# A mixture-of-experts decoder step: experts that add their rows to the residual in DRAM, instead of a later gather of them

## The chip, the cores and the metric

The kernel runs on one core of a Trainium2 chip. A core has five engines that each follow their own list of instructions and meet at semaphores: TensorE (PE, matmuls and transposes), VectorE (DVE), ScalarE (ACT), GpSimd (POOL) and SyncE (SP, which mainly issues DMA transfers). Sixteen DMA engines move data between DRAM and the core's memory. The metric is the time of one execution in microseconds (us). The kernel before took 2430.75 us, the median of three runs that lie between 2430.59 and 2433.07.

## What is computed

A step of a decoder with two layers. 1024 prompt tokens and 64 sample tokens, 1088 in all, with 1024 features, pass a first layer with a short convolution, then a second one with attention over dilated windows. Either layer ends in a mixture of experts: a router picks one group of four experts and in it two experts per token, and every token receives the sum of two gated expert outputs. In the middle shared keys and values are made from the first layer's result, and at the end the rows are normalised.

```python
def hierarchical_moe(xn, wg, bg, we, be, w1, w3, w2):
    pg = jax.nn.softmax(t @ wg + bg, axis=-1)
    gp, gi = lax.top_k(pg, 1)                               # the group
    le = jnp.take_along_axis(t @ we + be, gi, axis=1)       # the experts of that group
    ev, ei = lax.top_k(jax.nn.softmax(le, axis=-1), 2)
    gate = gp * ev / jnp.sum(ev, axis=-1, keepdims=True)
    expert = gi * EXPERTS_PER_GROUP + ei
    return routed_expert_ffn(t, expert, gate, w1, w3, w2)

def routed_expert_ffn(t, expert, gate, w1, w3, w2):
    # slots: the (token, expert) pairs ordered by expert, each expert's list padded to blocks of 128
    xs = t_pad[slot_tok].reshape(n_blocks, 128, d)
    def expert_block(xb, e):
        return (jax.nn.silu(xb @ w1[e]) * (xb @ w3[e])) @ w2[e]
    ys = lax.map(expert_block, (xs, block_expert)).reshape(n_slots, d)
    ys = ys * slot_gate[:, None]
    return jnp.zeros((n_tok + 1, d)).at[slot_tok].add(ys)[:n_tok]

def forward(x):
    for layer in range(2):
        h = h + mixer(rmsnorm(h, norm_mix[layer]))          # before layer 1's mixer: k, v from h
        h = h + hierarchical_moe(rmsnorm(h, norm_ffn[layer]), ...)
    return rmsnorm(h, norm_final)
```

## The kernel before

Tokens are padded to 1152 and lie in 9 tiles of 128 rows. All numbers are 32 bits wide; for a product that has to be exact each operand is split into a high part (ACT, `ACT.Copy` to a narrower type) and a low part (DVE, a subtraction), and three matmuls are added.

The program is a sequence of stages with a meeting of all engines between two of them: the convolution layer (`stage_conv`, L83), its routing (`stage_route`, L673) and experts (`stage_experts`, L838), the values (`stage_values`, L1304), the attention heads (`stage_heads`), the merging of their groups and the output projection (`stage_merge`, L1886), then routing and experts again, and the last stage (`stage_combine_out`, L1128). There is no scheduler: each engine's list is written out in a function of its own (`@block.vector`, `@block.sync` and so on), and the order in the list is the order of the work.

The residual h lies in the core's memory as `G.h` until the experts end. In the stages before the routing, `RouteFront` (L550) makes for every tile the logits and the normalised rows (`po_rows` in layer 0, `mh_rows` in layer 1, L651), which SP stores to `s_rows` in DRAM (L585).

Routing runs once for all tiles. DVE finds the group and the two experts with comparisons and maxima, and hands the arguments of two exponentials to ACT (L791, L792); a matmul counts the tokens per expert; a scan (L795) and some twenty small instructions make each pair's slot, its block and its place in the block. Two one-hot tiles are made of these, `hb` (which block, times the token's number, L816) and `hr` (which place, L818), and 18 matmuls of them (L756) give the list `slot_tok`: for each of at most 32 blocks the 128 tokens in it. The conversion of the first experts' weights (L736) stands on ACT's list around the two exponentials (L740, L742). The gates come last, L828 to L834.

In the experts TensorE goes from block to block: products with w1 and w3, the transposes of the hidden rows, transposes of the next block's rows, the product with w2. POOL gathers the rows of a block from `s_rows` into one buffer `xg` (L914), as soon as TensorE has transposed the rows that lay in it (L926), and tells TensorE when they have landed. The weights of an expert, three times 2 MB, are loaded by SP (L885) when the former expert's low parts are done, and split by ACT (L1003) and DVE (L1077). ACT copies the result of a block from the accumulators (`py`) to `ys` (L1023) and stores it itself to its place in `s_ys` (L1025). SP fills the unused blocks of `s_ys` with zeros (L904).

In the value stage and in the last one POOL gathers the two rows of every token from `s_ys` (L1372, L1154), DVE multiplies each with its gate and adds it to `G.h` (L1425, L1204), and ACT squares the sum for the norm. The value stage stores h to `s_h` (L1343), where the heads' stage takes it again. The last stage works in sets of three tiles, with three row buffers.

Of the kernel before, what the change touches and what calls it, by code (L numbers as in the profile page):

```python
# [14 lines left out]
D = 1024  # L15
# [4 lines left out]
P = 128  # L20
# [62 lines left out]
def stage_conv(nc, G, A, M, F, layer, R):  # L83
# [62 lines left out]
    with nc.Block() as block:  # L146
        @block.sync
        def _(sp):
# [19 lines left out]
            load_out(2, 3, 5, 8)  # L168
            for f in range(2, DK):
                sp.wait_ge(wl_ok, DK * f)  # L170
                load(f)
# [16 lines left out]
            for n in range(TILES - 1):  # L188
                F.store(sp, n)
            sp.wait_ge(stored, 16)  # L190

        @block.gpsimd
        def _(pool):
# [7 lines left out]
            pool.wait_ge(filled, 3)  # L201
            for n, k in enumerate(POOL_LOW):
# [347 lines left out]
class RouteFront:  # L550

    def __init__(self, G, A, tag, layer, R, c, below, order, banks, pl):
# [6 lines left out]
        self.stored = [S(f"{tag}_stored{u}") for u in range(2)]  # L559
        self.st = R.st  # L560
# [112 lines left out]
def stage_route(nc, G, A, tag, layer, R, F):  # L673
# [28 lines left out]
    slot_i = R.slot[:, :, :].rearrange("p k t -> p (k t)")  # L702
# [6 lines left out]
    hb = c.sb("hb", [P, 2 * T, MBLK], F32R)  # L709
# [8 lines left out]
    with nc.Block() as block:  # L718
        @block.sync
        def _(sp):  # L720
# [4 lines left out]
            for u in range(2):  # L725
                sp.wait_ge(F.stored[u], 16 * ((T + 1 - u) // 2))

# [18 lines left out]
        def _(pe):  # L746
# [4 lines left out]
            for n in range(2 * T):  # L751
# [4 lines left out]
                mm = pe.matmul(pl[2][:, 0:MBLK], hr[0:rows_in, n, :], hb[0:rows_in, n, :],  # L756
# [4 lines left out]
        def _(dve):  # L761
# [31 lines left out]
            F.normed(dve, T - 1)  # L793
            dve.wait_ge(count_ok, 1)
# [21 lines left out]
            dve.tensor_tensor(hb.rearrange("p (k t) b -> p k t b", k=2), same.rearrange("p (k t) b -> p k t b", k=2), tok, ALU.mult)  # L816
# [13 lines left out]
            link(dve.reciprocal(gp, s))  # L830
            link(dve.tensor_scalar(r, e2, 1.0, None, ALU.add))
            link(dve.reciprocal(r, r))
            tt(R.gates[:, 0], gp, r, ALU.mult)
            tt(R.gates[:, 1], R.gates[:, 0], e2, ALU.mult)  # L834
# [3 lines left out]
def stage_experts(nc, G, A, tag, layer, R):  # L838
# [8 lines left out]
    (blank, zero_ok, passed, index_ok, gathered, xt_ps, xh_ok, xl_ok, a_ok, b_ok, silu_ok, hid_ok, hid_ps, hh_ok, hl_ok,  # L847
     y_ok, ys_ok, stored) = (S(f"{tag}_{n}") for n in (
         "blank", "zero", "passed", "index", "gathered", "x_transposed", "x_high", "x_low", "w1_product", "w3_product",
# [1545 lines left out]
```

## Time and profile before

| | |
|---|---|
| median of three runs | 2430.75 us (2430.59 to 2433.07) |
| profiled execution | 2429.75 us, span 2428.0 us |
| TensorE | busy 2214.1 us, 91% of the span |
| VectorE | 1283.8 us, 53% |
| ScalarE | 975.2 us, 40% |
| GpSimd (POOL) | 300.6 us, 12% |
| blocks computed | 52, 25 in layer 0 and 27 in layer 1 |
| routing | 437 to 459 us, 1830 to 1852 us |
| experts | 459 to 946 us, 1852 to 2372 us |
| last stage | 2375 to 2428 us |

The stages have different limits, so the share of the whole span says little of one of them. Where TensorE is busy all the time, work of other engines costs nothing until TensorE waits for it; where it waits, the releaser in the view of waits tells for what. In a timeline the number in brackets is how long the engine had been idle before the instruction, and behind the arrow is what ended that.

### The profile page before, as it was taken

To read this page: it belongs to the slowest core of one execution; us is meant where nothing else is said; L and a number is where in the kernel's file an instruction comes from. 1 tells how busy PE (TensorE), PEld (TensorE's weight loads), DVE (VectorE), ACT (ScalarE), POOL (GpSimd) and SP (SyncE) were. 2 spreads that over 40 slices of the span, in tenths; PEclk is the share of its full clock that TensorE was granted. 3 is DMA by queue.
4 is the path that set the end of the run, shared out by engine and by line. 5 is a ranking of instruction groups with operands and counts; after the bars stand their busy time and mean duration, and the time that the engine had idled before them with its cause. 6 is when DMAs were issued, how large, how long until landed. Compare 5 with 4: busy or idle time off the path is not lost. (4 is left out here: it accounts for less than half of the span.)

```text
span 2428.0 us, 35171 instructions
## 1 busy us (share of the span) xinstructions
PE 2214.1 (91%) x12110; PEld 1936.5 (80%) x12111; DVE 1283.8 (53%) x1938; ACT 975.2 (40%) x1509; POOL 300.6 (12%) x226
## 2 busy tenths in 40 slices
PE   7999999599999995999999999994995999999980
PEld 7999988478888883879999999983884888888860
DVE  4434443555557744426545555553865455475545
ACT  5111122345557643212444334444333445464532
POOL 0000000000111101113212222212001000010003
PEclk9999999699999997999999999997996999999995
DMA  5011131557759884541443333456325557697556
GB/s 184 31 48 53 44 111 44 199 183 299 290 201 400 314 301 122 185 158 64 125 117 83 114 126 108 125 140 225 137 78 208 194 221 276 260 335 299 212 173 238
DMA packets 212310, 426.55 MB, mean 176 GB/s; under 512 B 34800, under 2 KB 87792, under 8 KB 208880
## 3 DMA queue, kind: packets, MB, share of 16 engines
q1 hardware_dynamic: 191296, 349.90, 41.6%
q0 software_dynamic: 12704, 46.14, 5.7%
q10 hardware_dynamic: 8208, 29.13, 3.0%
q8 instruction: 65, 1.06, 0.2%
q14 instruction: 37, 0.30, 0.0%
HBM read 350.15 MB, written 85.48 MB: 179 GB/s over the span
## 5 line engine op out<-in xcount | busy, mean ns | idle before, releaser
L1077 DVE TENSOR_TENSOR raw_low_w<-raw_w,raw_high_w 128x2048 fp32r<-128x2048 f32 x128 | 287.1, 2284 | 25.0 <-ACT raw_high_w L1003 23.5
L1680 PE MATMUL hd_pj<-lb_xh,lr_wh 128*128 128x384 f32 (+1 forms) x768 | 270.3, 352 | 5.2 <-PEq L1338 3.5
L1680 PE MATMUL hd_pj<-lb_xh,lr_wl 128*128 128x384 f32 (+1 forms) x768 | 252.0, 328 | 0.0
L1680 PE MATMUL hd_pj<-lb_xl,lr_wh 128*128 128x384 f32 (+1 forms) x768 | 252.0, 328 | 0.0
L1003 ACT ACTIVATE raw_high_w<-raw_w 128x2048 fp32r<-128x2048 f32 x120 | 222.9, 1910 | 23.8 <-DMA raw_w<-in_expert_w 23.8
L1077 DVE TENSOR_TENSOR e_wl_w<-raw_w,e_wh_w 128x2048 fp32r<-128x2048 f32 x64 | 143.8, 2288 | 161.4 <-ACT e_wh_w L1003 161.4
L229 PE MATMUL cv_pp<-lx_xh,lx_wh 128*128 128x384 f32 (+1 forms) x576 | 189.3, 329 | 3.0 <-DVE lx_wl L420 3.0
L229 PE MATMUL cv_pp<-lx_xh,lx_wl 128*128 128x384 f32 (+1 forms) x576 | 188.3, 327 | 0.0
L229 PE MATMUL cv_pp<-lx_xl,lx_wh 128*128 128x384 f32 (+1 forms) x576 | 188.3, 327 | 0.0
L940 PE MATMUL e_py<-e_wh_w,e_hh 128*128 128x512 f32 x416 | 170.6, 410 | 15.7 <-DVE e_hl L1091 9.8
L940 PE MATMUL e_pa<-raw_high_w,e_xh 128*128 128x512 f32 x416 | 167.8, 403 | 10.0 <-DVE e_xl L1087 4.9
L940 PE MATMUL e_pb<-raw_high_w,e_xh 128*128 128x512 f32 x416 | 168.7, 406 | 0.0
L940 PE MATMUL e_pa<-raw_high_w,e_xl 128*128 128x512 f32 x416 | 166.7, 401 | 0.0
L940 PE MATMUL e_pa<-raw_low_w,e_xh 128*128 128x512 f32 x416 | 166.7, 401 | 0.0
L940 PE MATMUL e_py<-e_wl_w,e_hh 128*128 128x512 f32 x416 | 165.7, 398 | 0.0
L940 PE MATMUL e_py<-e_wh_w,e_hl 128*128 128x512 f32 x416 | 165.6, 398 | 0.0
L940 PE MATMUL e_pb<-raw_high_w,e_xl 128*128 128x512 f32 x416 | 164.4, 395 | 0.0
L940 PE MATMUL e_pb<-raw_low_w,e_xh 128*128 128x512 f32 x416 | 164.3, 395 | 0.0
L1680 PEld LDWEIGHTS hd_pj<-lb_xh,lr_wh 128*128 128x128 f32 x768 | 145.5, 189 | 9.4 <-issue 6.1
L1769 ACT ACTIVATE ho_pr<-ho_sc,hd_ob 128x128 f32<-128x128 f32 (+1 forms) x192 | 86.3, 450 | 149.2 <-DVE hd_ob L1875 146.9
L1680 PEld LDWEIGHTS hd_pj<-lb_xl,lr_wh 128*128 128x128 f32 x768 | 145.4, 189 | 0.2
L1680 PEld LDWEIGHTS hd_pj<-lb_xh,lr_wl 128*128 128x128 f32 x768 | 144.6, 188 | 0.0
(279 smaller groups left out, 4579.3 us busy)
## 6 DMA issues: line engine op xcount, KB each, us to landing
raw_w<-in_expert_w SPq DMA_DIRECT2D x96, 2048.0 KB, 11.8
s_ys<-e_ys ACTq DMA_DIRECT2D x52, 512.0 KB, 6.2
s_ys<-e_zero SPq DMA_DIRECT2D x32, 512.0 KB
lr_wr<-in_w_heads SPq DMA_DIRECT2D x32, 512.0 KB, 5.5
mg_og<-s_og SPq DMA_DIRECT2D x24, 520.0 KB, 4.7
h<-in_conv_w_in_t SPq DMA_DIRECT2D x7, 1536.0 KB, 6.8
s_og<-hd_ob SPq DMA_DIRECT2D x16, 520.0 KB, 6.2
hd_vb<-out_o_v SPq DMA_DIRECT2D x16, 512.0 KB, 7.1
```

Source lines behind the costliest of these rows:

```text
L229: mm = pe.matmul(pair[part][:, v, 0:cn], w[u][:, k, part, :], x[:, k, c0:c0 + cn], start=(k == 0 and q == 0), stop=(k == DK - 1 and q == 2))
L940: mm = pe.matmul(out, a[:, k, :], b[m][:, k, cols], start=(n == 0), stop=(n == len(terms) - 1))
L1003: act.activation(wh[m][:, k, :], raw[m][:, k, :], ACT.Copy).then_inc(hi_ok[m], 1)
L1077: op = dve.tensor_tensor(wl[m][:, k, :], raw[m][:, k, :], wh[m][:, k, :].bitcast(F32), ALU.subtract)
L1680: mm = pe.matmul(pj[x % 2][:, 0:cn], w[:, q % 2, k, :], v[:, k, c0:c0 + cn], start=(k == 0 and m == 0), stop=(k == DK - 1 and m == 2))
L1769: act.activation(pr[:, m % 3, 0:width(a)], sc[:, m % 2, 0:width(a)], ACT.Exp, bias=stat(a, 0), scale=-1.0, accum_out=stat(a, 1)).then_inc( ...
```

## The change

The experts now add their rows to h in DRAM, and no later stage gathers them.

- The convolution's and the merge's stage store each tile of h to a new array `s_acc`, ahead of the tile's normalised rows (`keep`). `s_rows` and `s_acc` get 128 spare rows, filled with zeros in the convolution's stage. Empty slots of a block point at these.
- Routing takes the gates before the scan, splits them into two parts and puts them into `hb` beside the token's number, so that the same matmuls, 96 columns wide instead of 32, also give each slot's gate (`slot_gate`).
- In the experts DVE multiplies the hidden rows by the slot's gate in the instruction that multiplied the two halves. POOL gathers the first three blocks' rows, and then for each block the rows of the block three further on, waits for them, issues a scatter of `ys` that adds to the rows of `s_acc` (`compute_op=ALU.add`), and waits for it. ACT stores nothing, and copies the next result to `ys` only when the scatter before is done (`free`). SP fills no zeros.
- The value stage and the last one load the nine tiles of h from `s_acc` by SP, one semaphore per tile. The last stage goes tile by tile, with a row buffer for each.

```diff
@@ RouteFront
+    def keep(self, sp, n, added):
+        t = self.order[n]
+        sp.wait_ge(added, n + 1)
+        sp.dma_start(self.A["s_acc"][t * P:(t + 1) * P, :], self.G.h[:, t, :]).then_inc(self.kept, 16)
@@ stage_conv, SP (stage_merge likewise)
             for n in range(TILES - 1):
+                F.keep(sp, n, added)
                 F.store(sp, n)
+            F.keep(sp, TILES - 1, added)
@@ stage_route, DVE
             F.normed(dve, T - 1)
+            dve.wait_ge(exp_ok, 2)
+            link(dve.tensor_reduce(s, exp_t[:, 1], AX.X, ALU.add))
...
+            tt(gates[:, 1], gates[:, 0], e2, ALU.mult)
+            flat_gates = gates.rearrange("p k t -> p (k t)")
+            link(dve.tensor_copy(gate_parts[:, 0], flat_gates))
+            tt(gate_parts[:, 1], flat_gates, gate_parts[:, 0].bitcast(F32), ALU.subtract)
             dve.wait_ge(count_ok, 1)
             link(dve.tensor_tensor_scan(upto...))
...
-            dve.tensor_tensor(hb.rearrange("p (k t) b -> p k t b", k=2), same..., tok, ALU.mult)
+            dve.tensor_tensor(hb[:, :, 0, :].rearrange("p (k t) b -> p k t b", k=2), same..., tok, ALU.mult)
+            for n in range(2):
+                dve.tensor_tensor(hb[:, :, n + 1, :], same[:, :, :], per_pick(gate_parts[:, n].bitcast(F32), MBLK), ALU.mult)
...
             dve.wait_ge(tok_ok, 1)
-            link(dve.tensor_copy(R.slot_tok[:, 0:MBLK], pl[2][:, 0:MBLK]))
-            dve.wait_ge(exp_ok, 2)
-            link(dve.tensor_reduce(s, exp_t[:, 1], AX.X, ALU.add))
...
-            tt(R.gates[:, 1], R.gates[:, 0], e2, ALU.mult)
+            link(dve.tensor_scalar(empty[:, :], pl[2][:, 0:MBLK], 0.0, K.spare, ALU.is_equal, ALU.mult))
+            link(dve.scalar_tensor_tensor(out=R.slot_tok[:, 0:MBLK], in0=pl[2][:, 0:MBLK], scalar=-1.0, in1=empty[:, :],
+                                          op0=ALU.add, op1=ALU.add))
+            link(dve.tensor_copy(R.slot_gate[:, :], pl[2][:, MBLK:2 * MBLK]))
+            tt(R.slot_gate[:, :], R.slot_gate[:, :], pl[2][:, 2 * MBLK:3 * MBLK], ALU.add)
@@ stage_experts, POOL
+            def add_rows(b):
+                pool.tensor_copy(target[:, :], R.slot_tok[:, bass.ds(b, 1)]).then_inc(target_ok, 1)
+                pool.wait_ge(target_ok, b + 1 + ONE)
+                pool.wait_ge(ys_ok, b + 1 + ONE)
+                pool.sem_inc(passed, 1)
+                pool.indirect_dma_start(out=A["s_acc"][:, :], out_offset=bass.IndirectOffsetOnAxis(ap=target[:, 0:1], axis=0),
+                                        in_=ys[:, :], in_offset=None, bounds_check=bound, compute_op=ALU.add).then_inc(stored, 16)
+                pool.wait_ge(stored, b * 16 + 16)
+                pool.sem_inc(free, 1)
...
+            for b in range(1, 3):
+                next_rows(b)
+            with pool.Fori(0, MBLK - 1) as b:
+                with pool.If(b < last):
+                    next_rows(b + 3)
+                    add_rows(b)
+            add_rows(last)
@@ stage_experts, ACT and DVE
             def rows(b):
                 act.wait_ge(y_ok, b + 1 + ONE)
-                act.wait_ge(stored, b * 16 + ONE)
+                act.wait_ge(free, b + ONE)
                 act.activation(ys[:, :], py[:, :, :].rearrange("p a n -> p (a n)"), ACT.Copy).then_inc(ys_ok, 1)
-                act.dma_start(A["s_ys"][bass.ds(b * P, P), :], ys[:, :]).then_inc(stored, 16)
...
-                dve.tensor_tensor(hid[:, :], pb[:, :], hid[:, :], ALU.mult).then_inc(hid_ok, 1)
+                dve.scalar_tensor_tensor(out=hid[:, :], in0=pb[:, :], scalar=R.slot_gate[:, bass.ds(b, 1)], in1=hid[:, :],
+                                         op0=ALU.mult, op1=ALU.mult).then_inc(hid_ok, 1)
@@ stage_out (new, in place of stage_combine_out); the value stage loads h in the same way
+            for t in range(TILES):
+                sp.dma_start(G.h[:, t, :], A["s_acc"][t * P:(t + 1) * P, :]).then_inc(got[t], 16)
...
+            square(0)
+            for t in range(TILES):
+                if t + 1 < TILES:
+                    square(t + 1)
+                root(t)
```

On VectorE's list in the routing of layer 0 the names are `r_exp_t` and `r_col` (the exponentials and small columns), `r_gates`, `r_gate_parts` (the gates and their two parts) and `r_upto` (the scan); `r0_exp` is the semaphore of ACT's exponentials. Before, the scan follows the last normalised tile, and the gates stand behind the slot list:

```order
L651 SCALAR_TENSOR_TENSOR po_rows<-h,stats,po_gain 128x1024 [waits pof_stored0,pof_rstd]
L795 SCALAR_TENSOR_TENSOR r_upto<-table,r_pl 128x144 [waits r0_counted]
L766 TENSOR_TENSOR r_cmp<-r_upto,table 128x144 [waits r0_chain]
L797 TENSOR_REDUCE r_ex<-r_cmp 128x16 [waits r0_chain]
...
L825 MEMSET moe_slot_tok 128x2 [waits r0_chain]
L827 CAST moe_slot_tok<-r_pl 128x32 [waits r0_slot_tok,r0_chain]
L829 TENSOR_REDUCE r_col<-r_exp_t 128x9 [waits r0_exp,r0_chain]
L830 RECIPROCAL r_col<-r_col 128x9 [waits r0_chain]
L831 TENSOR_SCALAR r_col<-r_col 128x9 [waits r0_chain]
L832 RECIPROCAL r_col<-r_col 128x9 [waits r0_chain]
L766 TENSOR_TENSOR moe_gates<-r_col 128x9 [waits r0_chain]
L766 TENSOR_TENSOR moe_gates<-moe_gates,r_col 128x9 [waits r0_chain]
```

After the change they stand between the two:

```order
L665 SCALAR_TENSOR_TENSOR po_rows<-h,stats,po_gain 128x1024 [waits pof_stored0,pof_rstd]
L813 TENSOR_REDUCE r_col<-r_exp_t 128x9 [waits r0_exp]
L814 RECIPROCAL r_col<-r_col 128x9 [waits r0_chain]
L815 TENSOR_SCALAR r_col<-r_col 128x9 [waits r0_chain]
L816 RECIPROCAL r_col<-r_col 128x9 [waits r0_chain]
L784 TENSOR_TENSOR r_gates<-r_col 128x9 [waits r0_chain]
L784 TENSOR_TENSOR r_gates<-r_gates,r_col 128x9 [waits r0_chain]
L820 CAST r_gate_parts<-r_gates 128x18 [waits r0_chain]
L784 TENSOR_TENSOR r_gate_parts<-r_gates,r_gate_parts 128x18 [waits r0_chain]
L823 SCALAR_TENSOR_TENSOR r_upto<-table,r_pl 128x144 [waits r0_counted,r0_chain]
L784 TENSOR_TENSOR r_cmp<-r_upto,table 128x144 [waits r0_chain]
```

The wait for the exponentials has moved from behind the slot list to ahead of the scan, and the six gate instructions with it; two more follow them.

On POOL's list in the experts of layer 0, `e_xg` is the buffer of gathered rows, `e_ys` the block's result, and `e0_gathered`, `e0_stored` are the semaphores that the gather and the scatter raise when they have landed. Before, the loop over blocks holds one gather:

```order
L924 ISA
L924 COPY e_idx<-moe_slot_tok 128x1
L925 REGISTER_ALU
L914 DMA e_xg<-s_rows,e_idx 128x1024 [waits e0_index,e0_x_transposed]
L929 ISA
L923 UNCONDITIONAL_BRANCH [waits e0_gathered]
```

After the change it holds a gather and a scatter:

```order
L937 COPY e_idx<-moe_slot_tok 128x1
L938 REGISTER_ALU
L932 DMA e_xg<-s_rows,e_idx 128x1024 [waits e0_index,e0_x_transposed]
L942 ISA
L946 ISA [waits e0_gathered]
L946 COPY e_target<-moe_slot_tok 128x1
L947 REGISTER_ALU
L950 DMA s_acc<-e_ys,e_target 1280x1024 [waits e0_target,e0_rows]
L952 ISA
L962 UNCONDITIONAL_BRANCH [waits e0_stored]
```

Each of the two transfers is waited for before the other is issued; the rows that are scattered are those of the block three before the one that is gathered.

## Rows read from the trace of the kernel before

**Rows 1.** Waits of TensorE: line, releaser, us in total, times, longest

```profile
PE va_tp L1458 <- DVE ly_y L1440: 22.3, 1, 22.3
```

**Rows 2.** Windows: PE, PEld, DVE, ACT, POOL busy; clock, DMA share, GB/s

```profile
1894.00:2329.00 435.00, 434.88 (x2018) 353.78 (x2017) 247.09 (x157) 227.81 (x181) 39.71 (x49) 1.00 0.71 263
1700.00:1830.00 130.00, 128.35 (x692) 109.66 (x690) 90.95 (x149) 45.83 (x71) 0.00 (x0) 0.97 0.28 101
```

**Rows 3.** The same view: half of a two-block expert, then a single-block one

```profile
1921.00:1930.18 9.18, 9.18 (x48) 7.56 (x47) 9.03 (x5) 6.97 (x6) 0.00 (x0) 1.00 0.00 0
2147.30:2165.41 18.11, 18.11 (x86) 14.68 (x85) 15.49 (x10) 13.63 (x10) 1.66 (x3) 1.00 1.04 398
```

**Rows 4.** Timeline of POOL, experts, layer 1: start, us, instruction, [idle before <-releaser]

```profile
1877.23 1.03 POOL L914 DMA_INDIRECT e_xg<-s_rows,e_idx  x1 [7.92 <-PE e_tp L947]
1882.24 0.18 POOL L924 COPY e_idx<-moe_slot_tok 128x1 int32 x1 [3.97 <-DMA e_xg<-s_rows,e_idx]
...
1903.46 0.18 POOL L924 COPY e_idx<-moe_slot_tok 128x1 int32 x1 [8.32 <-DMA e_xg<-s_rows,e_idx]
...
1918.66 0.18 POOL L924 COPY e_idx<-moe_slot_tok 128x1 int32 x1 [5.54 <-DMA e_xg<-s_rows,e_idx]
...
2147.30 1.38 POOL L914 DMA_INDIRECT e_xg<-s_rows,e_idx  x1 [5.95 <-PE e_tp L947]
2155.87 0.27 POOL L924 COPY e_idx<-moe_slot_tok 128x1 int32 x1 [7.19 <-DMA e_xg<-s_rows,e_idx]
```

**Rows 5.** Timeline of VectorE, routing of layer 0, the last row of layer 1

```profile
444.14 0.45 DVE L795 TENSOR_TENSOR_SCAN r_upto<-table,r_pl 128x144 f32<-128x144 f32 x1
...
449.25 0.76 DVE L816 TENSOR_TENSOR r_hb<-r_same,table 128x576 fp32r<-128x576 f32 x1
...
456.74 0.17 DVE L766 TENSOR_TENSOR moe_gates<-moe_gates,r_col 128x9 f32<-128x9 f32 x1
...
1837.60 0.45 DVE L795 TENSOR_TENSOR_SCAN r_upto<-table,r_pl 128x144 f32<-128x144 f32 x1
```

**Rows 6.** Timeline of ScalarE, routing: the last exponential of either layer

```profile
451.04 0.19 ACT L742 ACTIVATE r_col<-r_col 128x9 f32<-128x9 f32 x1
...
1844.22 0.19 ACT L742 ACTIVATE r_col<-r_col 128x9 f32<-128x9 f32 x1
```

**Rows 7.** Timeline of TensorE: slot list of layer 0, first transposes of values

```profile
450.93 4.35 PE L756 MATMUL r_pl<-r_hb,r_hr 128*128 128x32 f32 x18 [6.83 <-DVE r_hr L818]
...
960.38 0.90 PE L1458 MATMUL va_tp<-ident,ly_y 128*128 128x128 f32 x3 [22.25 <-DVE ly_y L1440]
```

**Rows 8.** Timeline of VectorE: first instruction in the experts, either layer

```profile
459.27 0.11 DVE L1070 MEMSET e_zero<- 128x64 f32 x1 [2.36 <-PEq L718]
...
1851.73 0.11 DVE L1070 MEMSET e_zero<- 128x64 f32 x1 [1.34 <-PEq L718]
```

**Rows 9.** Timeline of POOL: the first gather of the value stage

```profile
948.32 1.00 POOL L1372 DMA_INDIRECT ly_y<-s_ys,moe_slot  x1 [47.09 <-POOLq L2189]
```

**Rows 10.** One line (L151): landing of eight loads of 512 KB

```profile
DMA to landing us min/median/max: 3.8/10.9/14.2
```

**Rows 11.** Timeline of the last stage, ScalarE's queue, ScalarE and VectorE

```profile
2371.67 0.34 ACTq L1025 DMA_DIRECT2D s_ys<-e_ys  x1
...
2415.13 1.06 ACT L1176 ACTIVATE c_junk<-h 128x1024 f32<-128x1024 f32 x1 [1.64 <-DVE h L1204]
2416.09 0.19 ACT L1176 ACTIVATION_READ_ACCUMULATOR c_junk<-h 128x1 f32 x1
...
2418.94 0.16 DVE L1212 TENSOR_SCALAR c_stats<-ssq 128x3 f32<-128x3 f32 x1
...
2419.58 3.68 DVE L1195 SCALAR_TENSOR_TENSOR c_rows<-h,c_stats,c_gain 128x1024 f32<-128x1024 f32 x3
```

**Rows 12.** Timeline of ScalarE: conversion of w2 of a single-block expert

```profile
762.55 3.72 ACT L1003 ACTIVATE e_wh_w<-raw_w 128x2048 fp32r<-128x2048 f32 x2 [1.79 <-DMA raw_w<-in_expert_w]
```

**Rows 13.** Timeline of TensorE: transposes of rows gathered from 2147.30

```profile
2163.56 1.04 PE L947 MATMUL e_tp<-ident,e_xg 128*128 128x128 f32 x8
```

More of the change, by code:

```diff
@@ L701, in stage_route @@
     slotf = c.sb("slotf", [P, 2 * T])[:, :]
-    slot_i = R.slot[:, :, :].rearrange("p k t -> p (k t)")
+    slot_i = c.sb("slot_i", [P, 2 * T], I32)[:, :]
+    gates = c.sb("gates", [P, 2, T])
+    empty = c.sb("empty", [P, MBLK])
     part_i = c.sb("part_i", [P, 2, 2 * T], I32)
@@ L1125, in stage_experts, with stage_out @@
     c.close()
-def stage_combine_out(nc, G, A, tag, R):
+def stage_out(nc, G, A, tag):
     S = G.sem
-    got = [S(f"{tag}_gathered{u}") for u in range(3)]
-    stored = [S(f"{tag}_stored{u}") for u in range(3)]
-    first, done, sq, var_ok, root_ok, rstd_ok, out_ok, g_ready = (S(f"{tag}_{n}") for n in (
-        "first", "added", "squares", "var", "root", "rstd", "out", "gain"))
+    got = [S(f"{tag}_loaded{t}") for t in range(TILES)]
+    sq, var_ok, root_ok, rstd_ok, out_ok, g_ready, warm, stored = (S(f"{tag}_{n}") for n in (
+        "squares", "var", "root", "rstd", "out", "gain", "warm", "stored"))
     c = Ctx(nc, tag + "_")
-    y = [[c.sb(f"y{u}{k}", [P, D]) for k in range(2)] for u in range(3)]
-    junk = c.sb("junk", [P, 2, D])
+    junk = c.sb("junk", [P, D])
     st = c.sb("stats", [P, 3, TILES])
     g = c.sb("gain", [P, D])
-    rows = c.sb("rows", [P, 3, D])
-    SETS = TILES // 3
+    rows = c.sb("rows", [P, TILES, D])
     def rows_of(t):
@@ L1309, in stage_values @@
     S = G.sem
-    got = [S(f"va_gathered{u}") for u in range(2)]
+    got = [S(f"va_loaded{t}") for t in range(TILES)]
     stored = [S(f"va_stored{u}") for u in range(2)]
-    (first, done, sq, var_ok, root_ok, rstd_ok, rows_ok, tr_ok, high_ok, low_ok, kept, prod, out_ok, warm) = (
-        S("va_" + n) for n in ("first", "added", "squares", "var", "root", "rstd", "rows", "transposed", "high", "low", "kept",
-                               "product", "out", "warm"))
+    (sq, var_ok, root_ok, rstd_ok, rows_ok, tr_ok, high_ok, low_ok, prod, out_ok, warm) = (
+        S("va_" + n) for n in ("squares", "var", "root", "rstd", "rows", "transposed", "high", "low", "product", "out", "warm"))
     c = Ctx(nc, "va_")
@@ L1419, in _ @@
             dve.memset(st[:, 2, 0:1], 1.0).then_inc(warm, 1)
-            def add(t):
-                n = rows_of(t)
-                dve.wait_ge(got[t % 2], 32 * (t // 2 + 1))
-                for k, s in ((0, first), (1, done)):
-                    dve.scalar_tensor_tensor(out=G.h[0:n, t, :], in0=y[0:n, t % 2, k, :], scalar=R.gates[0:n, k, t:t + 1],
-                                             in1=G.h[0:n, t, :], op0=ALU.mult, op1=ALU.add).then_inc(s, 1)
-                    dve.wait_ge(s, t + 1)
             def x_low(t):
@@ L2278, in layer_conv @@
     M.warm = cx.sb("warm", [P, 1])
+    M.zero = cx.sb("zero", [P, 64])
     stage_conv(nc, G, A, M, F, 0, R)
```

186 lines of the change are left out of this document (71 added, 115 removed).

## The prediction

> **What bounds the kernel now.** I read the waits of TensorE first. The reader is to see that one change of stage alone, the start of the value stage, holds TensorE for 22.3 us until VectorE has combined and normalised the first tile [rows 1]. The busy time by windows comes next: through the second layer's experts TensorE is busy 434.88 of 435.00 us [rows 2]. There the time is TensorE's, one block of 128 slots every 18.1 us, and anything that POOL or the DMA queues do is free until it makes TensorE late. So I looked at how near the two are. In an expert with two blocks the DMA engines stand idle for half a block (share 0.00), but in an expert with a single block they are full over its whole 18.11 us (1.04, 398 GB/s) [rows 3]. POOL's timeline shows the loop that the change lengthens: a gather issued at 1877.23 with the engines at little load is back 5.0 us later; in the first half of a two-block expert it takes 9.5 (1.1 of issue and the wait of 8.32 that ends at 1903.46), the next one 6.6 (1.0 and 5.54), and one in a stretch of single-block experts 8.6 [rows 4]. The rest of the block POOL is idle, waiting until TensorE has read the rows. Last I read the three places outside the experts where work is taken out or moved: routing, the value stage's start and the last stage.
>
> The profiled execution took 2429.75 us (its span is 2428.0), 1.0 us under the median of the runs, 2430.75. The sum is made against 2429.75.
>
> **Routing: gates before the scan.** Today VectorE goes from the row of L651 straight into the scan, at 444.14 in layer 0 and 1837.60 in layer 1 [rows 5]. ScalarE's two exponentials come later, since two weight conversions and a table load stand ahead of them on its queue: the last of them ends at 451.04 + 0.19 = 451.23 and 1844.22 + 0.19 = 1844.41 [rows 6]. Nobody minds, because the gates are taken at the end. After the change VectorE waits for the exponentials ahead of the scan, and behind that wait are the scan, the slots, the one-hot tiles and so TensorE's matmuls that make the slot list, the slot list itself and the first gather. The order of ScalarE does not change. The eight small instructions (six gates, two parts; the last of today's six starts at 456.74 and takes 0.17, one about every 0.22) add 8 x 0.22 = 1.75, so the scan starts at 451.23 + 1.75 = 453.0 instead of 444.14: +8.9, and at 1846.2 instead of 1837.60: +8.6. Two more tiles of the size of L816 cost 2 x 0.7 = +1.4. At the tail seven instructions become four: -0.6. TensorE's 18 matmuls of the slot list grow from 32 to 96 columns; they take 4.35 / 18 = 0.24 each now, and three transposes of 128 columns, also behind a pause, take 0.30 each [rows 7], so this is between 0 and 18 x 0.06 = 1.1, and I take 0, as 96 is short of 128. The stage has a little slack, as SyncE's wait for the last store of rows ends after VectorE: VectorE then waits 2.36 us for the change of stage in layer 0 and 1.34 in layer 1 [rows 8]. If the change itself costs 1.05 of either, the slack is 1.3 and 0.3. Sum: 8.9 + 1.4 - 0.6 - 1.3 = 8.4 and 8.6 + 1.4 - 0.6 - 0.3 = 9.1, together **+17.5**. I find no cover: TensorE has no other work in this stage. The bound below is +3.5, where only the added instructions count, 2 x (1.75 + 1.4 - 0.6) - 1.6; above, +21, with no slack and wider matmuls.
>
> **Value stage.** Eighteen gathers and eighteen combining instructions go, nine plain loads come. POOL's first gather is at 948.32 and TensorE's first transpose at 960.38 [rows 7, 9]. A load of 512 KB lands 3.8 us after its issue at the earliest [rows 10]. Issued at 947.5: landed 951.3, square 1.25, root chain 0.64 (both from [rows 11]), scaling about 0.8, so the transpose comes at about 954.3: **-6.1**. Later tiles bring nothing, since TensorE is the bound there. If the loads land as the median of that row, 10.9, the gain is zero.
>
> **Last stage.** Now the last store is issued at 2371.67, and the last scaling ends at 2419.58 + 3.68 = 2423.26 [rows 11]. After: the last scatter is issued at about 2371.7 and done 6.3 later (below), 2378.0; change of stage 0.6; load 3.8: 2382.4. Two squares of 1.25 on ScalarE (the second stands ahead of the first root), then variance, root and reciprocal, 2419.58 - 2418.94 = 0.64: first scaling at 2385.5. Then VectorE's period, 3.68 / 3 = 1.22 plus 0.64 = 1.86, nine times: 2402.3. The nine loads (4.7 MB at 398 GB/s, 11.9 us) are ahead of it. Gain 2423.3 - 2402.3 = **-21.0**; with loads as slow as 10.9, -14.
>
> **Free by cover.** The nine extra stores of h per layer lie in stretches where the DMA engines are at 0.28 [rows 2]. The zero-fill of unused blocks, the gate folded into the product of the hidden rows (an instruction on the same tile instead of another) and ScalarE's missing issue change nothing on TensorE's path.
>
> **The scatter in the experts.** The trace has no accumulating transfer, so this is bounded by gathers. POOL now does, one after the other and waiting for each, a gather, 0.5 us of index copies and handshakes, and the scatter. A gather at little load takes 1.0 of issue and 4.0 to its end, of which 0.52 MB at 398 GB/s are 1.3 and 2.7 are latency. The scatter also reads the row it adds to; I take twice the transfer and the same latency: 1.0 + 2.7 + 2.6 = 6.3 in the idle half. In the full stretch the gather is 1.4 + 2.7 + 4.5 = 8.6, so the scatter 1.4 + 2.7 + 9.0 = 13.1. The loop in a two-block expert: 9.5 + 13.1 + 6.6 + 6.3 + 1.0 = 36.5, against 2 x 18.1 = 36.2: even. In a single-block one 8.6 + 13.1 + 0.5 = 22.2 against 18.1: +4.1 each. A single-block expert is seen where ScalarE starts the conversion of w2 about 18 us after the one before; [rows 12] is the first of five such in a row, and there are 11 that aren't the last of a layer, 7 and 4. The first lateness is free, since rows landed at 2155.87 are transposed only from 2163.56 [rows 4, 13]: 7.7 per layer. So 7 x 4.1 - 7.7 = 21.0 and 4 x 4.1 - 7.7 = 8.7: **+29.7**. Another limit gives less: the read of 0.52 MB in a stretch that is already full is 1.3 a block, 8 blocks of the two runs, +10.5.
> Bounds: a scatter like a gather (8.6) fits into the block, 17.7 of 18.1, and costs 0 (below nothing it can't be, TensorE being busy throughout). Above, everything behind the issue doubles: 1.0 + 8.0 = 9.0 idle and 1.4 + 14.4 = 15.8 full; then 24.9 and 42.1, that is 11 x 6.8 - 15.4 = 59 and 19 x 5.9 = 112 for the other 19 experts that aren't last: +171. I take the middle value, because it is built from the parts of the row nearest to it.
> The Trainium skill speaks against this change: "Collectives: The Full Stack", section "The bandwidth ceiling: the fold count and why AG ≠ RS ≠ AR", says that adding in the DMA path costs no cycles of its own but two source reads, so that it moves at about half a copy's rate. No run here shows it yet. Taken for the whole landing that is the upper bound, +171; taken for the transfer alone, the term above.
>
> **Sum.** 17.5 - 6.1 - 21.0 + 29.7 = +20.1; 2429.75 + 20.1 = 2449.9, and with the 1.0 of the median some **2450 us**.
>
> **The rivals.**
> A, the other side: the scatter is as cheap as a gather. POOL's loop stays at 17.7 of 18.1 and the experts cost nothing: 2429.75 - 9.6 = 2420, faster. For it: POOL is idle half of every block. Against it: the engines are full just where the loop is tight. The point that decides is a scatter of 18.1 - 8.6 - 0.5 = 9.0 us in the full stretch.
> B: the whole landing doubles. Then the two-block experts are late too, and the time is 2429.75 - 9.6 + 171 = 2591. For it: a row-by-row read, add and write may wait twice for DRAM. Against it: part of 4.0 us of latency should not double.
> C: the volume alone. The loop fits, but the single-block runs stretch with the DMA engines: 2420 + 10.5 = 2431, no change. For it: 1.04 of share leaves nothing.
> D: the stall in routing doesn't appear, because the exponentials get ahead of the conversions, and only the added instructions count: 2450 - 17.5 + 3.5 = 2436. Against it: no place on ScalarE's queue changes.
>
> **How the numbers follow.** Forecast 0.40, A 0.24, B 0.15, C 0.13, D 0.08. A measurement of this kernel can tell some 0.2%, 4.9 us, from no change. The forecast's own range, with scatters of 12 to 14.5 us in the full stretch, is 2437 to 2475. Faster: A and a little of C and D, 0.29. Same: most of C and D, 0.15. Slower: the forecast, B and the rest, 0.56. The range 2416 to 2545 leaves out most of B and a little at the low end.
>
> **What would show it.** Routing: VectorE's scan starts within a microsecond of ScalarE's second exponential plus 1.75, and TensorE's wait ahead of the slot-list matmuls grows by about 9. Value stage: the 22.3 us fall to some 16. Last stage: 27 to 31 us from the last copy of ys to the last scaling, not 52. Experts: TensorE's waits on the rows of x, near nothing now, appear in the single-block runs and nowhere else, some 20 us in layer 0 and 9 in layer 1; the scatter's own time from issue to landing is about 5 in the idle half and 12 in the full one. A scatter under 8 us everywhere is A; TensorE waiting in two-block experts is B; TensorE waiting for weights instead of rows is C. I would be wrong altogether if the exponentials ran before the conversions or if the loads of the last stage did not overlap.

## The result, and the profile after

The changed kernel took 2483.51 us, the median of four runs between 2480.31 and 2485.06; the kernel before took 2430.67 beside it. The ratio is 1.0204, with a 95% interval of 1.0189 to 1.0219. The change costs 52.8 us where +20 was forecast: slower as forecast, inside the wide range (2416 to 2545), outside the forecast's own (2437 to 2475), and more than twice the size.

Its profiled execution has a span of 2478.5 us, 50.5 more than before. The same few instructions, read from both timelines, divide these 50.5 us by stage:

| stage | read from | forecast | measured |
|---|---|---|---|
| convolution | router's first maximum, 437.04 and 440.37 | 0 | +3.3 |
| routing, layer 0 | first gather, 459.71 and 471.71, less 3.3 | +8.4 | +8.7 |
| experts, layer 0 | first to last copy of ys, 431.9 and 464.2 | +21.0 | +32.3 |
| values to merge | last copy of ys to the next router's exponential | -6.1 | -3.0 |
| routing, layer 1 | exponential to first gather, 7.8 and 17.3 | +9.1 | +9.5 |
| experts, layer 1 | first to last copy of ys, 471.6 and 488.7 | +8.7 | +17.1 |
| last stage | last copy of ys to the end, 57.5 and 41.3 | -21.0 | -16.2 |
| first block, both layers | first gather to first copy of ys | 0 | -1.2 |

So routing came out as worked out, the two gains are smaller, and the experts, 49.4 us instead of 29.7, carry two thirds of the miss of 30. The first view is again the waits of TensorE (line, releaser, us in total, times, longest):

```profile
PE e_tp L982 <- POOLq L943: 37.3, 18, 5.3
PE r_pl L774 <- DVE r_hr L848: 33.8, 2, 17.0
PE va_tp L1439 <- DVE ly_y L1422: 19.6, 1, 19.6
```

The first line is new: TensorE waits 18 times for rows of x, which it never did between two blocks before. 25.3 of the 37.3 us lie in the two long runs of single-block experts, and 12.0 outside them, most of it in two-block experts. The wait ahead of the slot list is 33.8 us in the two layers, 10 more in each than before, when the same view had

```profile
PE r_pl L756 <- DVE r_hr L818: 13.7, 2, 6.8
```

The wait of the value stage is 19.6, not 22.3 [rows 1]. The window that TensorE filled before [rows 2] now has holes:

```profile
1894.00:2329.00 435.00, 410.73 (x1860) 332.49 (x1861) 244.10 (x161) 209.84 (x166) 103.34 (x86) 0.96 0.72 236
```

The holes are not the whole of the 49.4 us. Here is the window from the first to the last copy of ys in layer 0, before and after, and then one late block of it:

```profile
506.36:938.24 431.88, 424.46 (x1960) 344.40 (x1958) 255.72 (x165) 234.95 (x188) 41.57 (x44) 0.99 0.77 282
```

```profile
517.93:982.09 464.16, 434.75 (x1960) 349.05 (x1958) 256.36 (x165) 232.79 (x189) 116.98 (x95) 0.98 0.78 256
833.00:856.60 23.60, 18.29 (x75) 14.76 (x74) 15.69 (x9) 13.78 (x11) 5.80 (x4) 0.86 0.91 306
```

TensorE is busy 10.3 us longer with the same 1960 matmuls, and 6.0 longer in layer 1 (461.6 and 467.6), which makes 16.3 of the 49.4. In the late block, in which it first waits 5.3 us for its rows, the granted clock is 0.86 instead of 1.00: for a part of the block it stands at the lower of its two levels, 1.2 and not 2.4 GHz. So these 16 us go with the waits and are no second cause: POOL's loop, shown below, waits for no matmul in such a block and sets the pace.

In the routing VectorE waits where the working put it (timeline of VectorE, layer 0):

```profile
446.29 1.28 DVE L665 SCALAR_TENSOR_TENSOR po_rows<-h,stats,po_gain 128x1024 f32<-128x1024 f32 x1
454.35 0.19 DVE L813 TENSOR_REDUCE r_col<-r_exp_t 128x9 f32<-128x36 f32 x1 [6.78 <-ACT r_col L760]
...
456.11 0.45 DVE L823 TENSOR_TENSOR_SCAN r_upto<-table,r_pl 128x144 f32<-128x144 f32 x1
```

It is idle for 6.78 us until ScalarE's second exponential and takes eight small instructions in 1.76 us; the scan [rows 5] starts 12.0 us later than before, 8.6 of them behind the convolution's own 3.3.

One block in the run of single-block experts of layer 0, all engines, where a block took 18.1 to 18.4 us before:

```profile
809.16 1.03 ACT L1058 ACTIVATE e_ys<-e_py 128x1024 f32<-128x1024 f32 x1 [9.21 <-POOLq L953]
809.62 0.18 POOL L937 COPY e_idx<-moe_slot_tok 128x1 int32 x1 [10.29 <-DMA s_acc<-e_ys,e_target]
810.08 3.71 ACT L1038 ACTIVATE e_wh_w<-raw_w 128x2048 fp32r<-128x2048 f32 x2
810.64 1.07 POOL L932 DMA_INDIRECT e_xg<-s_rows,e_idx  x1 [0.83 <-POOL e_idx L937]
...
812.02 4.50 DVE L1107 TENSOR_TENSOR e_wl_w<-raw_w,e_wh_w 128x2048 fp32r<-128x2048 f32 x2 [7.97 <-ACT e_wh_w L1038]
...
816.69 11.42 SPq L910 DMA_DIRECT2D raw_w<-in_expert_w  x3
817.03 4.48 DVE L1107 TENSOR_TENSOR raw_low_w<-raw_w,raw_high_w 128x2048 fp32r<-128x2048 f32 x2
...
817.45 1.09 PE L982 MATMUL e_tp<-ident,e_xg 128*128 128x128 f32 x8 [3.26 <-POOLq L943]
817.59 1.77 POOL L946 COPY e_target<-moe_slot_tok 128x1 int32 x1 [5.88 <-DMA e_xg<-s_rows,e_idx]
...
820.22 2.77 POOL L950 DMA_INDIRECT s_acc<-e_ys,e_target  x1 [0.86 <-POOL e_target L946]
...
833.42 0.18 POOL L937 COPY e_idx<-moe_slot_tok 128x1 int32 x1 [10.43 <-DMA s_acc<-e_ys,e_target]
```

Read it by POOL: gather issued at 810.64, landed 817.59, index copied, scatter issued at 820.22, landed 833.42, index copied, and around again, 23.8 us. The gather takes 6.95 us (8.6 forecast, [rows 4]) and the scatter 13.20 (13.1 forecast). But the two copies with their handshakes (a handshake is the wait of POOL for the semaphore of its own copy), forecast at 0.5 together, take 2.63 and 1.02. In the two-block experts the loop is 37.35 us from one gather to the next but one:

```profile
611.21 1.07 POOL L932 DMA_INDIRECT e_xg<-s_rows,e_idx  x1 [0.83 <-POOL e_idx L937]
...
648.56 1.07 POOL L932 DMA_INDIRECT e_xg<-s_rows,e_idx  x1 [0.83 <-POOL e_idx L937]
```

Its copies with their handshakes take 1.05, 1.02, 2.15 and 2.72, 6.9 together, where 1.0 was forecast for all four. Its transfers are shorter than forecast: gathers of 7.71 and 4.62 (9.5 and 6.6 forecast) and scatters of 9.63 and 8.45 (13.1 and 6.3 forecast).

The last stage, all engines, from the last scatter on:

```profile
2439.02 1.58 POOL L950 DMA_INDIRECT s_acc<-e_ys,e_target  x1 [2.15 <-ACT e_ys L1058]
2449.89 4.79 SPq L1179 DMA_DIRECT2D h<-s_acc  x9
...
2454.96 1.06 ACT L1195 ACTIVATE c_junk<-h 128x1024 f32<-128x1024 f32 x1 [3.17 <-DMA h<-s_acc]
...
2472.57 1.28 DVE L1218 SCALAR_TENSOR_TENSOR c_rows<-h,c_stats,c_gain 128x1024 f32<-128x1024 f32 x1
```

From the scatter's issue to the first load are 10.87 us, against 6.3 + 0.6 in the working. The first square comes 5.1 us after the first load's issue, where 3.8 was taken, and the tiles then follow every 1.82 us, where 1.86 was worked out from [rows 11]. From the last copy of ys to the end of the last scaling are 36.7 us; the sign was 27 to 31.

### The profile page after: what moved, and what is told of

Its sections match the earlier page's. It is cut to its first block and busy times, and to the rows that moved or that the text cites. A ratio compares the mean times of both kernels' runs of the same rounds, so it can differ in the third digit from the quotient of the medians.

```text
span 2478.5 us, 35142 instructions
## 1 busy us (share of the span) xinstructions
PE 2234.6 (90%) x12110; PEld 1946.9 (79%) x12111; DVE 1239.6 (50%) x1927; ACT 971.0 (39%) x1516; POOL 423.5 (17%) x299
## 3 DMA queue, kind: packets, MB, share of 16 engines
q1 hardware_dynamic: 174400, 358.29, 41.3%
## 5 line engine op out<-in xcount | busy, mean ns | idle before, releaser
L1058 ACT ACTIVATE e_ys<-e_py 128x1024 f32<-128x1024 f32 x52 | 53.4, 1027 | 252.0 <-POOLq L953 187.8
```

Source lines behind the costliest of these rows:

```text
L1058: act.activation(ys[:, :], py[:, :, :].rearrange("p a n -> p (a n)"), ACT.Copy).then_inc(ys_ok, 1)
```

## The experiments

Each is an edit of the changed kernel, timed against the kernel before, unless it says otherwise. By *experts* I mean the span from the first to the last copy of ys in the two layers: 431.9 and 471.6 us before, 464.2 and 488.7 changed.

**e1, no addition.** The scatter writes its rows and does not add them, so what the later layer computes differs; layer 0 alone is compared.

```diff
-  bounds_check=bound, compute_op=ALU.add)
+  bounds_check=bound)
```

> The scatter writes its rows without adding them (this run leaves the addition to h out), all else as in the changed kernel. Theory 1 (POOL's loop of gather, scatter and two index copies, one after the other, is longer than a block, and the addition is what makes the scatter long): the scatter falls from 13.1 us in the runs of single-block experts to about a gather's 8, and from 8.5 to about 5 in the idle halves; POOL's loop is then about 18 us and the experts lose at most some 5 us in all, so 2483.5 - 45 = about 2438. Theory 2 (the added volume stretches the weights' loads): the read is gone too, so the same time, but TensorE's waits would have to be on weights before and gone now. Theory 3 (writing rows to DRAM through POOL's queue is slow whether it adds or not): the scatter stays at 12 to 13 us and the time at 2475 to 2485.

Measured: 2429.92 us, ratio 0.9988 (0.9978 to 0.9998); experts of layer 0 437.2 us. POOL's timeline in the same run of single-block experts:

```profile
805.58 2.20 POOL L950 DMA_INDIRECT s_acc<-e_ys,e_target  x1 [0.86 <-POOL e_target L946]
815.50 0.18 POOL L937 COPY e_idx<-moe_slot_tok 128x1 int32 x1 [7.71 <-DMA s_acc<-e_ys,e_target]
816.50 1.06 POOL L932 DMA_INDIRECT e_xg<-s_rows,e_idx  x1 [0.82 <-POOL e_idx L937]
823.89 1.35 POOL L946 COPY e_target<-moe_slot_tok 128x1 int32 x1 [6.33 <-DMA e_xg<-s_rows,e_idx]
```

The plain scatter takes 9.92 us in the full stretch, the adding one 13.20. The difference is 3.3 us, but it is not the price of the addition alone, since the loop is less late here too: in e2 and e12 the scatter that adds takes 10.6 and 9.4 in the same stretch. The write alone is longer than the gather of as many rows, 7.39. Theory 3 falls with the time. The loop of 20.5 us is still over a block, and 5 of the 32.3 us of lateness remain, as theory 1 has it.

**e2, both index copies ahead**, while the transfer before is in flight.

```diff
+  copy_index(3)
   with pool.Fori(0, MBLK - 1) as b: with pool.If(b < last):
-      next_rows(b + 3)   # copy index, gather, wait
-      add_rows(b)        # copy target, scatter, wait
+      next_rows(b + 3)   # gather
+      copy_target(b); landed(b + 3)
+      add_rows(b)        # scatter
+      copy_index(b + 4); added(b)
```

> POOL copies the index of the next transfer while the one before is in flight, so the two handshakes of about 1.05 us each leave the loop; the transfers are still one after the other. Theory 1: the loop falls from 23.7 to 21.6 us in the runs of single-block experts and from 37.5 to about 33 in two-block ones, under their 36.2; lateness stays in the two runs alone, 5 x 3.5 - 7.7 = 10 and 3 x 3.5 - 7.7 = 3, so 49 - 13 = 36 us come back: about 2447. Theory 2: no change, 2480 to 2485.

Measured: 2434.19 us, ratio 1.0005 (0.9995 to 1.0014); experts 433.8 and 471.0 us. All but 1.3 us of the 49.4 is back, with the same bytes, the same additions and the same order of transfers. Theory 2 falls as the cause of the loss. In POOL's timeline the scatter itself is shorter now:

```profile
802.12 1.60 POOL L956 DMA_INDIRECT s_acc<-e_ys,e_target  x1 [7.18 <-DMA e_xg<-s_rows,e_idx]
803.18 1.68 POOL L937 COPY e_idx<-moe_slot_tok 128x1 int32 x1
812.73 1.44 POOL L932 DMA_INDIRECT e_xg<-s_rows,e_idx  x1 [7.87 <-issue]
...
821.19 1.60 POOL L956 DMA_INDIRECT s_acc<-e_ys,e_target  x1 [6.82 <-DMA e_xg<-s_rows,e_idx]
```

It is issued at 802.12 and over by 812.73, 10.6 us, not 13.2, and the loop is 19.1 us. I had expected 21.6: the copies are not only their own length.

**e3, scatter not waited for before the next gather.**

```diff
   gather(b, idx[:, 0:1])
+  pool.wait_ge(stored, freed); pool.sem_inc(free, 1)
...
-  pool.wait_ge(stored, b * 16 + 16)      # behind the scatter's issue
-  pool.sem_inc(free, 1)
```

> POOL doesn't wait for a scatter before it issues the next gather; it waits for it behind that issue, and the next scatter still waits for the one before. Theory 1: nothing in POOL's loop is longer than a block any more, TensorE's waits for rows are gone, and the experts cost 0 to 10 us in place of 49: 2434 to 2444. Theory 2: the engines move the same bytes, so at most 10 us come back: over 2470, with TensorE waiting in the runs of single-block experts.

Measured: 2450.94 us, ratio 1.0077 (1.0061 to 1.0094); experts 438.6 and 479.7. TensorE's waits for rows between blocks are gone, as in e2, but 15 us remain in the experts. ScalarE's waits in the experts of layer 0 hint at where they come from. First this run, then e2:

```profile
ACT e_wh_w L1044 <- DMA raw_w<-in_expert_w: 36.3, 14, 5.4
ACT raw_high_w L1044 <- DMA raw_w<-in_expert_w: 21.5, 11, 3.7
```

```profile
ACT e_ys L1075 <- POOLq L961: 12.3, 4, 8.0
ACT e_wh_w L1055 <- DMA raw_w<-in_expert_w: 10.5, 8, 1.7
ACT raw_high_w L1055 <- DMA raw_w<-in_expert_w: 9.2, 10, 2.0
```

With gather and scatter in flight together ScalarE waits longer for weights, 57.8 us instead of 19.7; that this makes the 15 us was not tested. Overlap was the worse mending.

**e4, the exponentials ahead of the conversions.**

```diff
-  high(0)
   act.wait_ge(exp_in, 1)
   act.activation(exp_t[:, 1], exp_t[:, 0], ACT.Exp).then_inc(exp_ok, 1)
...
+  high(0)
   high(1)
```

> ScalarE's two exponentials stand ahead of both weight conversions in the routing. Theory: VectorE's wait of 6.8 us for the exponentials falls to that of a table load and two small instructions (1.3 + 0.4), so the scan starts some 6 us sooner in each layer: 2483.5 - 12 = about 2471. Rival: the weight conversions that now come after the exponentials make the first low parts and so the first products late, and the stage boundary moves by less than 3 us in all: about 2481.

Measured: 2466.99 us, ratio 1.0138 (1.0121 to 1.0155). VectorE does not wait any more (timeline, layer 0):

```profile
446.31 1.28 DVE L665 SCALAR_TENSOR_TENSOR po_rows<-h,stats,po_gain 128x1024 f32<-128x1024 f32 x1
447.50 0.19 DVE L813 TENSOR_REDUCE r_col<-r_exp_t 128x9 f32<-128x36 f32 x1
...
449.26 0.45 DVE L823 TENSOR_TENSOR_SCAN r_upto<-table,r_pl 128x144 f32<-128x144 f32 x1
```

The scan starts at 449.26 instead of 456.11, 6.85 us sooner, and the first gather by 6.84. The stall was ScalarE's order and nothing else; the rival falls.

**e5, e2 and e4 together, and the zeros of the spare rows written later.**

> The index copies ahead, the exponentials ahead of the conversions, and the zeros of the spare rows written later in the convolution's stage (behind the loads of the router's weights). If the parts add up: 2434 - 13 for the routing (6.5 a layer by the stages of the run with the exponentials first) = 2421; if the early zeros are what made the convolution's stage 3.3 us longer, 3 less, 2418, and the exponentials' arguments are ready at 442.9 as before and not at 446.2. If that stage's 3.3 us have another cause, its end stays at 440.4 and the time at 2421.

Measured: 2420.08 us, ratio 0.9935 (0.9921 to 0.9948). This version beats both kernels, by 14.6 us that beside it. The convolution's stage still ends 3 us late: the early zeros are not its cause.

**e6, only the scatter's index ahead.**

```diff
   next_rows(b + 3)      # copy index, gather
+  copy_target(b); landed(b + 3)
   add_rows(b)           # scatter, wait
```

> Only the copy of the scatter's index is made ahead (while the gather is in flight); the copy for the next gather stays between the scatter and the gather. Theory 1 (each block costs what POOL's chain is longer than the block): the loop loses about 1.05 to 1.4 us, 22.4 in the runs of single-block experts and about 36.2 in two-block ones: 7 x 4.3 - 7.7 = 22 and 4 x 4.3 - 7.7 = 9.5, so 31 of the 49 us stay: about 2465. Rival (one copy of the two is what matters, for instance because it alone falls on VectorE's long subtractions): 2435 to 2440 or 2480 to 2484.

Measured: 2438.31 us, ratio 1.0014 (1.0002 to 1.0025); experts 438.2 and 472.6. One copy of the two brings 42 of the 49 us, which is the rival's number. The DMA engines' view shows what changed (busy share in tenths and GB/s, 40 slices). First two blocks of this run, 779 to 818 us, then two of the changed kernel, 786 to 833:

```profile
DMA  9999999999999999999999999999999999999999
GB/s 407 410 384 389 389 391 403 395 382 393 389 414 407 407 349 273 277 286 330 399 410 414 386 389 384 407 403 380 389 386 391 410 403 416 370 269 273 277 326 399
```

```profile
DMA  9999992889999999999999999308999999999999
GB/s 411 396 385 389 401 363 89 251 370 422 404 377 293 157 343 263 251 253 349 403 406 396 387 394 366 136 7 216 370 418 422 404 261 157 321 298 267 256 350 385
```

Here the engines are never idle; in the changed kernel they run nearly empty once a block (2 in the 7th slice, 3 and 0 in the 26th and 27th). Where a scatter adds, bytes fall to between 250 and 300 GB/s at a full share in both.

**e7, one more handshake behind the scatter.**

```diff
   pool.sem_inc(free, 1)
+  pool.tensor_copy(target[:, :], R.slot_tok[:, bass.ds(b, 1)]).then_inc(target_ok, 1)
+  pool.wait_ge(target_ok, 2 * b + 2 + ONE)
```

> One more copy of an index with its handshake stands behind the scatter, three in a block where the changed kernel has two; nothing else moves, no byte more goes through the DMA engines. Theory 1: nearly every block becomes 1.05 us longer, some 45 blocks that wait for POOL: 2483.5 + 45 = about 2528. Theory 2 (the DMA engines' volume sets the pace): POOL has time for it, under +10: 2484 to 2493.

Measured: 2485.60 us, ratio 1.0209 (1.0193 to 1.0225); experts 462.2 and 489.3. A handshake more costs 2 us, not 45, and the experts take 1.4 us less than in the changed kernel. That is the number of theory 2, which e2 had ruled out as the cause, and it goes against theory 1 as I had put it. POOL's timeline:

```profile
799.21 2.73 POOL L950 DMA_INDIRECT s_acc<-e_ys,e_target  x1 [0.91 <-POOL e_target L946]
811.43 0.19 POOL L954 COPY e_target<-moe_slot_tok 128x1 int32 x1 [9.49 <-DMA s_acc<-e_ys,e_target]
812.20 0.18 POOL L937 COPY e_idx<-moe_slot_tok 128x1 int32 x1 [0.58 <-POOL e_target L954]
813.22 1.08 POOL L932 DMA_INDIRECT e_xg<-s_rows,e_idx  x1 [0.83 <-POOL e_idx L937]
...
822.52 2.72 POOL L950 DMA_INDIRECT s_acc<-e_ys,e_target  x1 [0.91 <-POOL e_target L946]
```

The copy is there, 0.77 us from 811.43 to 812.20, and the scatter before it takes 12.22 us instead of 13.2. The loop is 23.3 long. So the transfers are no fixed terms: their time changes with when they are issued. TensorE still waits for POOL (35.8 us, 18 times).

**e8, two buffers for ys**, in two tiles of h's memory, so that ScalarE waits for the scatter before the last one.

```diff
-  in_=ys[:, :]
+  in_=G.h[:, u, :]          # u = b % 2, the loop over b written out by twos
-  begin(pool, index_ok, xg_ok, target_ok, free)
+  begin(pool, index_ok, xg_ok, target_ok, free, free)
```

> ScalarE copies results to two buffers in turn (two tiles of h's memory, which is free there), so it waits for the scatter before the last one and no longer for the last one. POOL's loop is untouched: both index copies and both waits are in it. Theory 4, formed after three handshakes cost no more than two: the loop that sets the pace runs through ScalarE (scatter done, ys copied, then behind it on ScalarE's list the conversions, VectorE's low parts, SyncE's loads of the next weights, and the scatter ends only when these have drained). Then the wait of ScalarE for POOL (106.8 us in layer 0 of the changed kernel) goes, weights are loaded on time, and 35 us or more of the 49 come back: 2435 to 2448. Theory 1 (POOL's chain by itself is longer than the block) expects no change, since that chain is the same: 2475 to 2484.

Measured: 2472.28 us, ratio 1.0142 (1.0116 to 1.0168); experts 456.2 and 488.5. ScalarE's wait for POOL is gone, but the experts still lose 41 of the 49 us, and TensorE still waits for rows:

```profile
PE e_tp L982 <- POOLq L942: 31.0, 8, 4.6
```

Theory 4 names a part of the loop, not what sets it.

**e9, w2's conversion ahead of the copy of ys.**

```diff
-  rows(b - 1)
   with act.If(e > before):
       high(2, e, y_ok, b)
+  rows(b - 1)
```

> On ScalarE's list the conversion of w2 stands ahead of the copy of ys, not behind it; one buffer, POOL's loop untouched. Theory 4: the loads of the next w2 no longer wait for the scatter, those of w1 and w3 still do; about half of the 49 us come back, 2450 to 2465. Theory 1: no change, 2478 to 2486.

Measured: 2485.83 us, ratio 1.0211 (1.0170 to 1.0252); experts 459.0 and 492.6. No gain, against theory 4 once more.

**e10, the kernel before again**, one execution.

> The kernel before, once more, for its convolution's stage alone. If the 3.3 us by which that stage ends later in every variant of the change come from the change, the router's first maxima start at 437.0 again and the granted clock is 1.00 from 320 to 330 us; if they come from the chip's clock in that execution, they start near 440 with the clock at 0.83 there.

Measured: 2430.43 us; the router's first maximum is at 437.27. The windows from 320 to 330 us, of this run and of the changed kernel (columns as in [rows 2]):

```profile
320.00:330.00 10.00, 9.91 (x44) 8.21 (x45) 9.48 (x9) 4.81 (x6) 1.43 (x1) 1.00 0.74 285
```

```profile
320.00:330.00 10.00, 9.40 (x34) 7.60 (x35) 8.17 (x8) 3.85 (x5) 1.92 (x2) 0.83 0.72 271
```

So the 3.3 us belong to the change: the maximum comes at 437.04 and 437.27 in the two traces of the kernel before, and between 439.65 and 440.87 in all twelve of the change and its variants. An estimated 1.7 of the 3.3 go to a granted clock of 0.83 instead of 1.00 in these 10 us. What in the change brings that on was not found.

**e11, only the gather's index ahead**, and **e12, e6 with e7's handshake behind the scatter.**

```diff
   next_rows(b + 3)          # e11: gather
   add_rows(b)               #      copy target, scatter
+  copy_index(b + 4); added(b)
```

> The other one of the two index copies is made ahead: that for the next gather, while the scatter is in flight; the copy for the scatter stays between the gather's landing and the scatter's issue, where VectorE's long subtraction holds POOL. Theory 1 (the length of POOL's chain): one handshake is left, as in the run with the scatter's index ahead, so the same time, 2435 to 2442. Theory 5 (what decides is how soon after the gather the scatter is issued: 2.6 us later it meets the next weights' loads, lands late, and ScalarE, held by it, starts the loads after these late in turn): it stays near the changed kernel, 2470 to 2486.

> The scatter's index ahead, as in the run at 2438, and one more copy with its handshake behind the scatter's landing, so that POOL's chain has two handshakes again, both ahead of the gather. Theory 1: the chain is as long as in the changed kernel, 2475 to 2484. Theory 5: the scatter is still issued right behind the gather's landing, so little is lost: 2438 to 2446.

Measured, e11: 2454.59 us, ratio 1.0112 (1.0061 to 1.0163), but its four runs lie between 2436.63 and 2475.84. The same program lands on either theory's number or between them. Only the fastest of the four was traced; its experts take 434.6 and 472.9, 4.0 us more than before. e12: 2453.28 us, ratio 1.0080 (1.0063 to 1.0097), experts 445.5 and 477.0, between both theories. Its waits of TensorE for rows:

```profile
PE e_tp L993 <- POOLq L945: 15.4, 15, 2.2
```

They are many and short, 2.2 us at most: the loop is a little longer than a block. Neither theory is right alone. With one handshake in the loop, behind the scatter (e6), it just keeps up; with one ahead of the scatter (e11) it seems to be on the edge, though no late execution of it was traced; with two behind it (e12) the experts lose 19 us; with the changed kernel's two, one of them ahead of the scatter, by 49.

## Why the prediction was off

**The experts, +29.7 forecast, +49.4 measured: the step that failed is "0.5 us of index copies and handshakes".** It has no row: in the kernel before, POOL's copy ran while POOL had nothing to do, and its length did not show. Each copy is followed by a wait of some 0.85 us for its own semaphore, 1.02 to 1.05 in all, and by up to 2.72 where VectorE is subtracting. In the single-block loop this is 3.65 instead of 0.5, and with a gather of 6.95 and a scatter of 13.20 makes the 23.8 of the trace. In the two-block loop it is 6.9 instead of 1.0. The transfers there are 5.1 us shorter than forecast, and even so the forecast's "even" (36.5 on 36.2) becomes 37.35, so that these experts lose as well; the sign "in the single-block runs and nowhere else" was wrong with it. e2 shows the step: take the copies out of the chain, and the loss is 1.3 us.

**The scatter's terms.** In the late blocks of the single-block runs 13.1 was right to 0.1. That is partly luck: 13.1 was to hold in any full stretch, but in the loaded half of the two-block experts (the last of each layer aside) the scatter takes 9.1 to 10.9, and in the single-block runs of e2, e6 and e12 10.6, 10.5 and 9.4. In the idle half it was 7.8 to 8.7, not 6.3. Rival A falls in the changed kernel, with 13.2 where it needed 9.0. Rival B's doubled landing falls in the full stretch, 13.2 and not 15.8, but in the idle half its 9.0 was nearer than my 6.3, and its sign, late two-block experts, did come, by way of the handshakes.

**A sum of fixed terms was the wrong form, too.** e6 takes 2.6 us of copy and handshake from ahead of the scatter, and the single-block loop falls by 4.2, from 23.8 to 19.6; e7 puts 0.77 behind the scatter of the late loop, which then is 23.3. The trace of the changed kernel offers a reason, which stays argued: behind the scatter ScalarE waits for the buffer of ys, its conversions, VectorE's subtractions and so SyncE's loads of weights follow, and the engines run empty; the next scatter then meets all three loads at once. e8 and e9 loosened two links of that and got back 8 and 1 us of the 49. What holds the late loop at 23 to 24 us is not settled.

**Rival C** may have been worth more than its chance, in another place: in the single-block run the loops are 19.1 to 20.9 in e2 and about 19.6 in e6, near the 18.4 of the kernel before plus the 1.3 of the added volume. That the volume sets them was not shown.

**Routing** was right, 18.2 against 17.5, with the cause shown by e4. I had looked for cover and found none; the cover was a line's place on ScalarE, which the change left alone.

**The gains**, -21.0 and -6.1, came out as -16.2 and -3.0. One term was mis-sized in both: the last scatter, 10.9 and 11.5 us from issue to the first load and not 6.9. Of these 6.9 the 0.6 for the change of stage has no row. In the value stage I had the loads issued when VectorE's preparation ends; in the changed kernel that ends at 989.1, but the first load waits for the scatter until 995.9.

**The convolution's stage** I had at nothing for the stores of h. It is 3.3 us longer, from a cause not found.

**Slips in the working.** The two-block loop of rival B adds up to 41.9, not 42.1, which makes its bound +167 and not +171. The terms of the value stage add up to 954.0, not 954.3. Neither changes a reading.

## What to carry to other kernels

A serial loop on an idle engine is free only until its length reaches the period of the engine that it feeds; then the handshakes in it count, also those that a trace of the uncrowded loop shows as idle time, and one of them can cost more than its own length (e6) or nothing (e7). Before adding a transfer to such a loop, add up all that it issues, with the waits for its own small instructions, and take whatever does not depend on the landing out of it: here two copies of 128 numbers were worth 48 us. In layer 0 taking them out of the chain gave back 30.4 us (e2), and leaving out the addition 27.0 (e1). When a result is needed earlier than before, look at what stands ahead of its producer on the queue and move the producer too.

## What the runs showed of the hardware

POOL's instructions take longer beside VectorE's long subtractions. The copy of 128 indices, 0.18 us when alone, took 1.77 from 817.59 to 819.36, and the second of VectorE's two subtractions began, behind the first, at 819.2; the scatter's issue, beside the second one, took 2.77 instead of 1.58.

A transfer that adds occupies the DMA engines about twice as long as one that copies. The line of POOL's queue in the page of the changed kernel, and in that of e1 (packets, MB, share of 16 engines' span):

```profile
q0 software_dynamic: 15552, 56.63, 9.5%
```

```profile
q0 software_dynamic: 15552, 56.63, 6.2%
```

The first is 235 us. The kernel before had 5.7% of 2428.0, 138 us for 90 gathers, 1.54 each. Of the 235, 56 gathers are 86, which leaves 149 for 52 scatters, 2.87 each, 1.9 times a gather. In e1, with the same packets and bytes and no addition, it is 151 us of a span of 2431.4; by the same 86 for the gathers a plain scatter is 1.25, and the adding one 2.3 times that. The Trainium skill, "Collectives: The Full Stack", section "The bandwidth ceiling: the fold count and why AG ≠ RS ≠ AR", has the adding step of a ring collective at half the rate of the copying one, for its second source read; this case's scatter, another kind of transfer, agrees in the main, with 1.9 and 2.3 times. The landing did not double, though: at most 13.2 against 9.9 in the full stretch (e1).
